# Attention stage of a hybrid decoder step: far keys and biases loaded tile by tile, two history tables turned inside attention, last output store issued a stage later

### Which function is being tuned?

```python
DILATED = ((128, 1), (512, 4), (2048, 16))
def dilated_attn_prompt(q, k, v, window, dil, slopes):
    ...
    sc = jnp.einsum('bnqchd,bnkchd->bnchqk', qb, kk, preferred_element_type=f32)
    sc = sc - slopes[:, None, None] * (delta * dil).astype(f32)
    sc = jnp.where(valid[None, :, None, None], sc, NEG_INF)
    m = jnp.max(sc, axis=-1, keepdims=True)
    p = jnp.exp(sc - m)
    den = jnp.sum(p, axis=-1, keepdims=True)
    o = jnp.einsum('bnchqk,bnkchd->bnqchd', (p / den).astype(v.dtype), vv,
                   preferred_element_type=f32)
    ...
def s5_ssm(u, s0_re, s0_im, ...):
    ...
    _, _, x_re, x_im = lax.associative_scan(comb, (a_re, a_im, bu_re, bu_im), axis=1)
    y = (jnp.einsum('ntgp,gcp->ntgc', x_re, c_re) - jnp.einsum('ntgp,gcp->ntgc', x_im, c_im))
```

### Which lines change?

The one far load of keys becomes three. The 384 columns of keys that the tiles at dilation 4 need (MID on) are loaded first, with their bias, each with a semaphore of its own; the other two halves of 768 columns are issued in visits 3 and 4, each behind the V load of its visit, and the wide tiles' bias behind the second. GpSimd waits for the middle part alone before tile 4, and for both halves before tile 8. The two loads of the sample's cached keys go from visits 3 and 5 to visits 6 and 7. VectorE makes the last quarter of the far table. TensorE turns two of the four table pieces in the last two visits of attention, through the banks of the scores, and ScalarE copies them back; the next block turns the other two. The last tile's four stores are issued in the next block, behind the sample's loads.

```diff
--- before.py
+++ after.py
@@ -1338,7 +1338,8 @@
...
 CACHE_HALVES = (slice(0, CACHE // 2), slice(CACHE // 2, CACHE))
-CACHE_LOADS = {3: CACHE_HALVES[0], 5: CACHE_HALVES[1]}
+CACHE_LOADS = {6: CACHE_HALVES[0], 7: CACHE_HALVES[1]}
+FAR_LOADS = {3: 0, 4: 1}
 
@@ -1458,6 +1459,27 @@
...
 
+TURNED_AHEAD = 2
+BY_POOL = 3
+
+
+def far_part(x, of, gs):
+    count = gs.stop - gs.start
+    if of == "c":
+        return x[:, gs].rearrange("p g (o c) -> p g o c", o=1).broadcast_to([P, count, TBL, CH])
+    return x[:, gs].rearrange("p g (b o) -> p g b o", o=1).broadcast_to([P, count, TBL, CH])
+
+
+def last_far_table(v, keep, hist, down_w, temp, tabled):
+
+    down_c, far = keep["tables"]["down_c"], tokens_down(hist["lags_z"])
+    gs = slice(BY_POOL * PICK // P, GROUPS)
+    v.tensor_tensor(far[:, gs], far_part(down_c[:, 0], "c", gs), far_part(down_w[:, 0], "b", gs), ALU.mult).then_inc(tabled, 1)
+    v.tensor_tensor(temp, far_part(down_c[:, 1], "c", gs), far_part(down_w[:, 1], "b", gs), ALU.mult).then_inc(tabled, 1)
+    v.wait_ge(tabled, 2)
+    v.tensor_tensor(far[:, gs], far[:, gs], temp, ALU.add).then_inc(tabled, 1)
+
+
 def history_tables(nc, pool, keep, hist, down_w, tabled):
@@ -1472,16 +1494,12 @@
...
 
-    def part(x, of, gs):
-        count = gs.stop - gs.start
-        if of == "c":
-            return x[:, gs].rearrange("p g (o c) -> p g o c", o=1).broadcast_to([P, count, TBL, CH])
-        return x[:, gs].rearrange("p g (b o) -> p g b o", o=1).broadcast_to([P, count, TBL, CH])
+    part = far_part
     every = slice(0, GROUPS)
     tt(near, part(down_c[:, 0], "c", every), part(down_b[:, 0], "b", every), ALU.mult)
     tt(far, part(down_c[:, 1], "c", every), part(down_b[:, 1], "b", every), ALU.mult)
     tt(near, near, far, ALU.add)
-    for g in range(0, GROUPS, n):
+    for g in range(0, BY_POOL * n, n):
         gs = slice(g, g + n)
@@ -1520,13 +1538,22 @@
...
 
-def far_loads(sp, t, early):
+MID = HALO - 4 * P
+
+
+def mid_loads(sp, t, early):
 
     near = HALO - P
-    kT, bias = early["kT"], early["bias"]
-    sp.dma_start(kT[:, :, 0:near], t["kT_all"][:, :, 0:near]).then_inc(early["far_loaded"], 16)
-    sp.dma_start(bias[:, 2], t["bias_p"][:, 2]).then_inc(early["far_loaded"], 16)
-    sp.dma_start(early["bias16"][:], t["bias16"]).then_inc(early["far_loaded"], 16)
+    sp.dma_start(early["kT"][:, :, MID:near], t["kT_all"][:, :, MID:near]).then_inc(early["mid_loaded"], 16)
+    sp.dma_start(early["bias"][:, 2], t["bias_p"][:, 2]).then_inc(early["bias2_loaded"], 16)
+
+
+def far_load(sp, t, early, half):
+
+    at = slice(half * MID // 2, (half + 1) * MID // 2)
+    sp.dma_start(early["kT"][:, :, at], t["kT_all"][:, :, at]).then_inc(early["far_loaded"], 16)
+    if half:
+        sp.dma_start(early["bias16"][:], t["bias16"]).then_inc(early["bias16_loaded"], 16)
 
@@ -1537,6 +1564,13 @@
...
     return pw[:, x].rearrange("p n (g o) -> p g n o", o=1)[:, :, n:n + 1].broadcast_to([P, GROUPS, 1, GC])
+
+
+def store_o(sp, t, late, back):
+    s = back.u % UNROLL
+    for e in range(LANES if back.wide else 1):
+        rows = slice(e * Q16, (e + 1) * Q16) if back.wide else slice(0, P)
+        sp.dma_start(t["o_all"][back.level][back.rows(e), :], late["o"][rows, s]).then_inc(late["o_stored"][s], 16)
 
@@ -1581,7 +1616,7 @@
...
             sp.dma_start(t["lru_s"], early["h_s"]).then_inc(keep["state_stored"], 16)
-            far_loads(sp, t, early)
+            mid_loads(sp, t, early)
 
@@ -1595,6 +1630,8 @@
...
                     load_v(sp, t, early, tile)
+                if tile is not None and tile.u in FAR_LOADS:
+                    far_load(sp, t, early, FAR_LOADS[tile.u])
                 if tile is not None and tile.u == len(TILES) - 2:
@@ -1602,12 +1639,9 @@
...
                     sp.dma_start(late["cache"][:, 0, at], t["cache_kT"][:, at]).then_inc(late["k_cached"], 16)
-                if back is not None:
+                if back is not None and back.u < len(TILES) - 1:
                     sp.wait_ge(o_out, back.u + 1)
-                    s = back.u % UNROLL
-                    for e in range(LANES if back.wide else 1):
-                        rows = slice(e * Q16, (e + 1) * Q16) if back.wide else slice(0, P)
-                        sp.dma_start(t["o_all"][back.level][back.rows(e), :], o[rows, s]).then_inc(o_stored[s], 16)
+                    store_o(sp, t, late, back)
             visits(visit)
@@ -1616,7 +1650,7 @@
...
             pool.wait_ge(near_loaded, 16)
-            pool.wait_ge(far_loaded, 48)
+            pool.wait_ge(mid_loaded, 16)
             for tile in TILES:
@@ -1629,6 +1663,7 @@
...
                 if tile.wide:
+                    pool.wait_ge(far_loaded, 32)
                     at = slice(tile.start, tile.start + LANES)
@@ -1706,9 +1741,21 @@
...
 
+            def turn_tables(b):
+
+                pe.wait_ge(scored, HEADS * len(TILES))
+                pe.wait_ge(tabled, 3 * (b + 2))
+                for x, of in enumerate(("table_h", "lags_z")):
+                    for n in range(PICK // P):
+                        at = (b * PICK // P + n) * P
+                        last = pe.transpose(s_ps[:, x, b * PICK + n * P:b * PICK + (n + 1) * P], hist[of][:, at:at + P], keep["ident"][:])
+                last.then_inc(tables_turned, 1)
+
             def visit(tile, back):
                 if back is not None:
                     turn(back)
+                if back is not None and back.u >= len(TILES) - TURNED_AHEAD:
+                    turn_tables(back.u - len(TILES) + TURNED_AHEAD)
                 if tile is not None:
@@ -1733,6 +1780,11 @@
...
                             dve.tensor_copy(dst, src).then_inc(pT_out, 1)
+                if back is not None and back.u == len(TILES) - 2:
+                    dve.wait_ge(shifted, 6)
+                    dve.wait_ge(tabled, 3)
+                    temp = p[:, back.u % 2, 0:2].rearrange("p h n -> p (h n)").rearrange("p (g b c) -> p g b c", g=PICK // P, b=TBL)
+                    last_far_table(dve, keep, hist, down_w, temp, last_tabled)
                 if tile is not None:
@@ -1741,8 +1793,10 @@
...
                         dve.wait_ge(bias1_loaded, 16)
+                    elif tile.level == 1:
+                        dve.wait_ge(bias2_loaded, 16)
                     else:
-                        dve.wait_ge(far_loaded, 48)
+                        dve.wait_ge(bias16_loaded, 16)
                     for h in range(HEADS):
@@ -1777,6 +1831,12 @@
...
                                        accum_out=o[:, s, D_ATT + HEADS + h:D_ATT + HEADS + h + 1]).then_inc(p_done, 1)
+                if back is not None and back.u >= len(TILES) - TURNED_AHEAD:
+                    b = back.u - len(TILES) + TURNED_AHEAD
+                    act.wait_ge(tables_turned, b + 1)
+                    for x, of in enumerate(("table_h", "lags_z")):
+                        cols = slice(b * PICK, (b + 1) * PICK)
+                        act.activation(hist[of][:, cols], s_ps[:, x, cols], ACT.Copy)
                 if back is not None:
@@ -1888,6 +1948,7 @@
...
             sample.loads(sp)
+            store_o(sp, t, late, TILES[-1])
             for dst, name in ((turn_i, "ssm_turn"), (pick, "ssm_pick"), (skip, "ssm_d"), (x0[:], "ssm_x0")):
@@ -1960,8 +2021,8 @@
...
                 else:
-                    pe.wait_ge(near_out, FOUR)
-                    pe.wait_ge(far_out, FOUR)
+                    pe.wait_ge(near_out, FOUR - TURNED_AHEAD)
+                    pe.wait_ge(far_out, FOUR - TURNED_AHEAD)
                 fill(stage_ps[:, k % 2], k).then_inc(stage_done, 1)
@@ -1971,9 +2032,9 @@
...
             def turn_tables(b):
-                if b:
-                    pe.wait_ge(near_out, b)
-                    pe.wait_ge(far_out, b)
+                if b > TURNED_AHEAD:
+                    pe.wait_ge(near_out, b - TURNED_AHEAD)
+                    pe.wait_ge(far_out, b - TURNED_AHEAD)
                 for x, (of, done) in enumerate(((table, near_done), (table_far, far_done))):
@@ -1996,8 +2057,9 @@
...
 
-                pe.wait_ge(near_out, p // 2 + 1)
-                pe.wait_ge(far_out, p // 2 + 1)
+                if p // 2 >= TURNED_AHEAD:
+                    pe.wait_ge(near_out, p // 2 + 1 - TURNED_AHEAD)
+                    pe.wait_ge(far_out, p // 2 + 1 - TURNED_AHEAD)
                 if p >= 2:
@@ -2048,13 +2110,11 @@
...
 
-            turn_tables(0)
-            turn_tables(1)
+            turn_tables(2)
             pe.wait_ge(hist["uh_loaded"], 64)
             history(0)
-            turn_tables(2)
+            turn_tables(3)
             history(1)
-            turn_tables(3)
             sample.scores(pe, 0)
@@ -2121,16 +2181,14 @@
...
             def copy_tables(b):
-                act.wait_ge(near_done, b + 1)
+                act.wait_ge(near_done, b + 1 - TURNED_AHEAD)
                 act.activation(table[:, b * FOUR:(b + 1) * FOUR].rearrange("p g n -> p (g n)"), stage_ps[:, 0], ACT.Copy).then_inc(near_out, 1)
```

(14 more changed lines are left out.)

### Where does the old version spend its time?

How to read it: one execution, slowest core, us unless ns; L and a number is a source line. 1 busy time by engine, 2 the same in 40 slices (tenths; PEclk the granted TensorE clock), 3 DMA queues, 4 the chain that set the end, 5 groups by cost and what they waited for, 6 DMA issues and landing times. The chain is left out here.

```text
span 857.3 us, 13651 instructions; the slowest of 8 cores (846.6 to 857.3 us)
## 1 busy us (share of the span) xinstructions
PE 782.0 (91%) x5037; PEld 651.7 (76%) x5037; DVE 514.6 (60%) x1078; ACT 453.4 (53%) x886; POOL 281.1 (33%) x461
## 2 busy tenths in 40 slices
PE   4979899999999999999999899997799798984997
PEld 4879888888888888888888588756686585662783
DVE  4569788464655736647457492256365189457764
ACT  5878888274472653744625571546365134076431
POOL 0022333600388888840000000007569596000000
PEclk9989999999999999999999999997699699996999
DMA  8575443303314134042025270019748740470432
GB/s 249 192 223 179 148 148 111 114 17 138 110 38 148 45 104 132 16 148 85 25 68 160 86 150 18 16 32 258 235 149 255 205 127 7 58 224 8 139 107 107
DMA packets 50095, 102.50 MB, mean 120 GB/s; under 512 B 10586, under 2 KB 35890, under 8 KB 47066
## 3 DMA queue, kind: packets, MB, share of 16 engines
q1 hardware_dynamic: 50028, 101.63, 39.4%
HBM read 81.39 MB, written 19.62 MB: 118 GB/s over the span
## 5 line engine op out<-in xcount | busy, mean ns | idle before, releaser
L790 PE MATMUL tok_ps<-w_hi,x_hi 128*128 128x512 f32 (+2 forms) x512 | 198.4, 388 | 0.0
L791 PE MATMUL tok_ps<-w_lo,x_hi 128*128 128x512 f32 (+2 forms) x512 | 192.7, 376 | 0.0
L792 PE MATMUL tok_ps<-w_hi,x_lo 128*128 128x512 f32 (+2 forms) x512 | 191.7, 374 | 0.0
L765 PE MATMUL ch_ps<-x_hi,w_hi 128*128 128x256 f32 (+1 forms) x432 | 130.1, 301 | 11.5 <-DVE w_lo L1048 11.4
L766 PE MATMUL ch_ps<-x_lo,w_hi 128*128 128x256 f32 (+1 forms) x432 | 122.8, 284 | 0.0
L767 PE MATMUL ch_ps<-x_hi,w_lo 128*128 128x256 f32 (+1 forms) x432 | 122.7, 284 | 0.0
L942 ACT ACTIVATE z<-tok_ps,rs 128x1024 f32<-128x1024 f32 (+2 forms) x38 | 34.0, 907 | 162.4 <-PE tok_ps L792 137.2
L792 PEld LDWEIGHTS tok_ps<-w_hi,x_lo 128*128 128x128 f32 (+1 forms) x512 | 94.3, 184 | 21.6
L791 PEld LDWEIGHTS tok_ps<-w_lo,x_hi 128*128 128x128 f32 (+1 forms) x512 | 94.5, 185 | 20.4
L790 PEld LDWEIGHTS tok_ps<-w_hi,x_hi 128*128 128x128 f32 (+1 forms) x512 | 94.2, 184 | 20.6
L1096 DVE SCALAR_TENSOR_TENSOR xc<-yaT_xa,few,xc 128x256 f32<-128x256 f32 x144 | 83.2, 581 | 29.4 <-ACT xc L911 24.6
(11 more groups left out here) (385 smaller groups left out, 1620.3 us busy)
## 6 DMA issues: line engine op xcount, KB each, us to landing
x_tok<-in_x_tok SPq DMA_DIRECT2D x32, 512.0 KB, 8.5
x_raw<-in_xT SPq DMA_DIRECT2D x15, 1024.0 KB, 6.7
w_ring<-in_w_hist SPq DMA_DIRECT2D x11, 384.0 KB, 4.3
s_cache<-in_w_out SPq DMA_DIRECT2D x8, 512.0 KB, 9.5
mid_v_all<-z SPq DMA_DIRECT2D x20, 192.0 KB, 2.5
mid_kT_all<-kT_stage SPq DMA_DIRECT2D x20, 192.0 KB, 5.8
v_tiles<-mid_v_all SPq DMA_DIRECT2D x20, 192.0 KB, 7.5
mid_u_hist<-z SPq DMA_DIRECT2D x28, 128.0 KB, 2.1
```

What stands on the lines that cost most here:

```text
L765: pe.matmul(out, w_hi[:, k, cols], xh[:, k, 0:n], start=(k == 0), stop=False)
L790: pe.matmul(out, xh, w_hi[:, k, c0:c1], start=(k == 0), stop=False)
L791: pe.matmul(out, xh, w_lo[:, k, c0:c1], start=False, stop=False)
L792: last = pe.matmul(out, xl, w_hi[:, k, c0:c1], start=False, stop=(k == KT - 1))
```

### How long did it take before?

| what | us |
|---|---|
| median of 3 runs (860.8 to 896.53) | 862.95 |
| profiled execution, its own time | 859.09 |
| span of the slowest core in it (core 3) | 857.3 |
| attention on core 3: first score to the next block's first matmul | 583.57 to 680.04 |
| last copy of an attention output (ScalarE, L1782) begins | 676.51 |
| last far-table step of GpSimd (L1468) begins | 675.22, takes 1.26 |
| loads of the far keys and biases issued (SyncE, L1527 to L1529) | 584.86 to 587.23 |
| GpSimd's fourth state-weight step (L1390), ahead of the first key copy, ends | 599.33 |
| last key copy of GpSimd in attention (L1635) ends | 649.66 |
| first history product (TensorE, L2006) begins | 684.49 |
| copy of one turned table of 128x512 (ScalarE, L2125) | 0.60 |

### What was predicted before the run?

TensorE sets attention's pace, stopped before tile 4 by GpSimd's wait for far biases. Terms: 12.4 + 1.7 - 1.5 = 12.6, less 2 for queued stores, about 10.5 us from about 861: 850.5 us, range 846 to 857.

### Faster or slower?

The edit saved 0.76% of the run time.

The changed kernel takes 853.89 us (median of 5 runs, 852.41 to 855.46); the kernel before takes 860.8 us beside it. The ratio is 0.9924, with a 95% interval of 0.9900 to 0.9948: faster by 4.5 to 8.6 us, where 10.5 were forecast. Every ratio here is taken over the fast executions alone; in the others the cores of one die or both ran longer at a lower clock, so a ratio can differ from the quotient of the medians. The profiled execution took 854.38 us, the span of its slowest core (core 1) is 852.6 us, and by core the spans go from 841.2 to 852.6 us.

The account below looks back on a forecast made before the run.

Parts of the forecast that it names:

- the 3 us that the turning was to give back: Next block: with two table pieces turned early, first history product 2.5 us after start instead of 4.45; about 3 us back.
- the stall before tile 4: Attention before tile 4: TensorE's stop and the low clock after it go, 6.31 + 1.36 + 4.75 = 12.4 us saved.
- The far halves: Loads in attention: at some 300 GB/s they land near 616, before GpSimd's first wide copy near 618.
- The output stores behind the far halves: Attention, before tiles 5 and 6: VectorE waits for output stores queued behind these loads; 2 us taken off the gain.
- The wait of the wide tiles for V: Attention: far halves and moved cache loads delay V tiles and stores, TensorE stops and loses its clock; 865 us.
- a cost of 1 to 2 us: Turning two table pieces in attention: 4.3 us of transposes, perhaps 1 us of wait, about 3 us back later.
- The late stores: End of attention: SyncE no longer issues the last four stores behind the last output copy; 1.7 us saved.

### Why was the prediction partly right?

The time, 853.89 us, fell into the forecast range of 846 to 857, and the change made the kernel faster as forecast, but by 6.5 us by the ratio (6.9 by the medians) instead of 10.5. That it fell into the range owes something to the range's width: the 3 us that the turning was to give back came out at nothing, and 1.4 us went to a wait that stood in no term. Below, a tile's step is the time from one V product to the next, and all such times, unless a core is named, are means of the 8 cores, counted from the core's first score of attention.

**The main cause of the gain is as forecast: the stall before tile 4 is gone.** Before, on core 3, GpSimd's first key copy waited 9.45 us for the last of 4.1 MB of far keys and biases, TensorE stopped 6.31 us, and its granted clock then stood near half (0.52 mean from 610.5 to 623.6). With the loads split by need TensorE goes on without a stop; on core 1 its granted clock is 1.00 from 598 to 618. A kernel with the new loads alone, tables and last stores as before, takes 0.9912 of the time before (0.9888 to 0.9937), all of the change's gain. A kernel with all but the loads takes 1.0037 (0.9993 to 1.0081). Within the loads, how much comes from waiting for a third of the bytes and how much from moving the sample's cached keys out of visits 3 and 5 wasn't tried apart.

**The size of that term was too large.** I took 12.4 us from the one core that was slowest. There it was right: on core 3 the V product of tile 3 comes 12.3 us earlier. But on the mean of the 8 cores it comes 10.9 us earlier (27.0 instead of 37.9 us after the first score).

**The far halves came too late for GpSimd, without harm on the slowest core.** They were to land near 616 us, before GpSimd's first wide copy. They released that copy at 616.0 to 620.4 us, and GpSimd waited 2.8 to 5.7 us for them on every core. On the slowest core TensorE wasn't held up by that: the first wide copies ended at 623.1, and TensorE scored the first wide tile at 630.1.

**The output stores behind the far halves were named, and cost 2.8 us instead of 2.** On core 1 VectorE waits 3.28 and 3.54 us for them before tiles 5 and 6, and the lead shrinks from 10.9 to 8.1 us between tiles 3 and 5. With each store issued ahead of the large load of its visit, the step from tile 4 to tile 5 falls from 7.8 to 5.7 us, and the 2.8 us are back. That kernel takes 0.9888 of the time before (0.9861 to 0.9916), which isn't shown to be less than the change's 0.9924, as its lead over the change shrinks from 2.5 us at tile 7 to 0.7 at the first matmul of the gate, the block behind the state space stage. The Trainium skill says, in "DMA: Bandwidth & Descriptors", section "Queues, rings and completion order", that each DMA engine takes the descriptors of one ring in order, and that SyncE's transfers have one ring on each of these engines. The trace agrees with a short store waiting there behind a long load: with the order of issue reversed and the same bytes, VectorE's longest wait for a store fell from 5.0 to 2.1 us over all cores.

**The wait of the wide tiles for V was in the prediction only as a way to slower, not in the sum.** From tile 7 to tile 9 the kernel takes 14.0 us instead of 12.6. On six cores TensorE waits 0.6 to 1.7 us for the first wide V tile, where before it waited on none. A turning (the transposes of p) at the lower clock follows on six cores, where it did on two before. The V load queued behind the sample's cached keys, whose load the change had moved there: with it moved to visit 2 the step from tile 7 to 8 is 5.2 us again (6.2 after). But that kernel takes 0.9929 of the time before (0.9899 to 0.9959), no less than the change, since other steps became longer.

**The step that failed: turning two table pieces early was to give about 3 us back in the next stage.** I followed TensorE there, and TensorE did more than said: its first history product comes 1.4 us after the stage's first matmul instead of 4.5 (forecast: 2.5). But VectorE's first step of that stage needs two things, TensorE's first pair of products and the copy of the loaded u by ScalarE, and in the kernel before both were ready together, 7.6 and 7.5 us after the stage's start. The change brings the products to 4.0 us and leaves the copy at 7.8, so VectorE begins after 7.9 us, as before (7.8). On core 1 TensorE then waited 4.61 us for VectorE before the fifth product, and the lead of 10.9 us at the first product was 7.7 at VectorE's first step. VectorE waits for the copy because it writes its products over the loaded u. With its products and sums in a place of their own, the tables still turned early, VectorE starts after 4.4 us, the gate begins 3.3 us earlier than in the change, and the kernel takes 0.9864 of the time before (0.9823 to 0.9905). Own buffers without the early turning weren't tried; without it the products were ready only after 7.0 to 7.6 us (in three kernels), so by my estimate own buffers alone would gain VectorE under 1 us there.

In attention the turning costs 2.4 us from tile 9 to tile 11 (16.2 us with it, 13.8 without), of which 1.3 come back, since the last V product then takes 3.1 instead of 4.4 us to its output copy. So it costs about 1 us there; my sum had a cost of 1 to 2 us, close in size, but as 5 out and 3 back, which isn't how it went. At the first matmul of the gate the kernels with and without the turning are even (169.9 and 170.0 us). Without the turning the kernel takes 0.9896 of the time before (0.9869 to 0.9923), not shown to differ from the change as a whole.

**The late stores gave what was said, but only to the next stage's start.** From the last output copy to that stage's first matmul it is 1.8 us instead of 3.5 (forecast: 1.7). Between two kernels that differ in these stores alone, both with the new loads and without the turning, that matmul comes 1.4 us earlier (85.8 and 87.2 us), but the gate's first matmul at the same time (170.0 and 170.1), and the times, 0.9896 and 0.9912 of the kernel before, aren't shown to differ.

The sum, to the next stage's start: 10.9 for the stall, 2.8 off for the stores, 0.3 back, 1.4 off for V, 2.0 off and 1.0 back for the last visits with the turning, 1.8 for the late stores: 7.8 us. At the gate 7.0 are left, at the end of the span 5.9. Where these last 1.9 us go isn't known.

### What carries over to other kernels?

Splitting a load by need pays when the trace shows its last byte releasing a stopped TensorE; here the work at the lower clock after the stop cost as much again (6.1 us behind 6.3). But a large load that is put between small ones delayed what was issued behind it: issue first the stores whose buffers are waited for. Before work is moved out of a stage to start it sooner, list everything that the stage's first steps wait for, with the time at which each is ready. Where two are ready together, moving one gains nothing, and moving both may.

### What did the runs show that I had not expected?

A stop of 0.92 us was followed by the low clock: TensorE's matmuls before 618.52 ran at full clock (granted 1.00 from 612 to 618), and the turning from 621.43 took 2.77 instead of 1.48 us. In the stretch before the stop the step was already slack (the score at 615.79 took 1.81 instead of 1.57 us). Among the wide tiles a turning took 2.82 us after a stop of 1.68. But no rule follows for the stop alone: in the kernel before a turning there took 2.74 us with no stop ahead, and in the kernel with own buffers a stop of 1.79 us at the same place (core 3) was followed by a turning at full clock, 1.53 us.

More work at the end of attention made the last product faster: with the transposes just before it, it took 3.1 us from the start of tile 11's V product to its output copy, without them 4.4. In the change this product ran at the higher clock on all 8 cores. In the kernel with the new loads and late stores but no early turning it did so throughout on one core, and three cores waited 0.8 to 1.0 us inside it besides. One group of its matmuls, on core 1 of each kernel, with the transposes and without:

```profile
668.93 0.32 PE L1734 MATMUL o_ps<-v_tiles,pT 128*32 128x64 f32 x8
```

```profile
662.96 0.44 PE L1734 MATMUL o_ps<-v_tiles,pT 128*32 128x64 f32 x8
```
